# The second expert bias as a one-hot product in each block, and down weights as two neighbouring rows to a partition

### Which function is being tuned?

```python
def expert_block(args):
    xblk, e = args
    hh = xblk @ w1[e] + b1[e]                       # w1 (32, 1024, 2048)
    glu = jnp.minimum(hh[:, :D_FF], SWIGLU_LIMIT)
    lin = jnp.clip(hh[:, D_FF:], -SWIGLU_LIMIT, SWIGLU_LIMIT)
    act = glu * jax.nn.sigmoid(SWIGLU_ALPHA * glu) * (lin + 1.0)
    return act @ w2[e] + b2[e]                      # w2 (32, 1024, 1024)
...
y = jax.ops.segment_sum(yb * row_gate[:, None], row_tok, num_segments=t + 1)[:t]
```

### What was edited?

- Each block adds its second bias by two products of a one-hot matrix `sel2` with a table `bias2`, which holds the 32 rows of `b2` in high and low parts on 128 partitions. The dense gates' transposes, `bias_rows` and their four scatters go.
- ScalarE, no longer GpSimd, writes `sel` and `sel2`, after reading the expert's number into a register.
- The first bias enters after the fifth of eight pieces of `w1`, not before the first; in half blocks the product covers 64 rows.
- A piece of `w2` puts two neighbouring rows of 4 KB to a partition, not two rows that lie 128 apart; the transposes of the activations read every second column to match.

```diff
             def load_w2(e, i, j, k):
                 sp.wait_ge(e_lo, chunk(i, j) - ERAW + 1)
-                sp.dma_start(e_raw[raw_slot(i, j)].rearrange("p (a n) -> p a n", a=2),
-                             a["exp_w2"][one(e), k * 2 * P:(k + 1) * 2 * P, :].rearrange(
-                                 "o (a p) n -> p (o a) n", p=P)).then_inc(e_loaded[raw_slot(i, j)], 16)
+                sp.dma_start(e_raw[raw_slot(i, j)], a["exp_w2"][one(e), k * 2 * P:(k + 1) * 2 * P, :].rearrange(
+                    "o (p a) n -> p (o a n)", a=2)).then_inc(e_loaded[raw_slot(i, j)], 16)
...
-            def next_sel(i, e1, half):
-                pool.wait_ge(sel_used, i + 1)
-                hold()
-                to = sel_half[:, 0:H] if half else sel
-                pool.tensor_copy(to, cst[:, bass.ds(e1 + C_EYE3, 1)].broadcast_to((P, H if half else P))).then_inc(sel_ready, 1)
...
-            def add_bias_rows(t):
-                pool.wait_ge(gb_out, 2 * t + 2)
-                hold()
-                pool.indirect_dma_start(a["out"], bass.IndirectOffsetOnAxis(ap=lval[:, t * TOP_K, 0:1], axis=0),
-                                        bias_rows[t], None, bounds_check=L - 1, oob_is_err=False,
-                                        compute_op=ALU.add).then_inc(acc_init, 16)
-                pool.wait_ge(acc_init, 16 * t + 16)
-                hold()
...
+            def one_hot(to, i):
+                e = i if isinstance(i, int) and i < 2 else act.value_load(
+                    items_i[0:1, bass.ds(i + ITEMS, 1)], min_val=0, max_val=N_EXPERTS - 1)
+                col = slice(C_EYE3 + e, C_EYE3 + e + 1) if isinstance(e, int) else bass.ds(e + C_EYE3, 1)
+                return act.activation(to, cst[:, col].broadcast_to((P, P)), ACT.Copy)
+
+            def write_sel(i):
+                if not (isinstance(i, int) and i == 0):
+                    act.wait_ge(sel_used, i)
+                one_hot(sel, i).then_inc(sel_ready, 1)
+
+            def write_sel2(i):
+                if not (isinstance(i, int) and i == 0):
+                    act.wait_ge(sel2_used, i)
+                one_hot(sel2, i).then_inc(sel2_ready, 1)
...
                 for j in range(AHEAD, ESPL):
                     hi_e(i, j)
+                if not (isinstance(i, int) and i == 1):
+                    write_sel2(i - 1)
                 if half_b:
                     lower_y(i - 2)
                 act_high(i - 1, half_a)
                 for j in range(ESPL, MOE_N - 1):
                     hi_e(i, j)
+                write_sel(i + 1)
                 if half:
                     lower_up(i)
...
-                                            F(A_AC, 2, COL)[0:m, hf, c * P:(c + 1) * P], ident[0:m, 0:m])
+                                            F(A_AC, 2, 2, P, 2)[0:m, hf, c // 2, :, c % 2], ident[0:m, 0:m])
...
+            def add_bias(one_hot, o, part, table, half):
+                r = slice(part * H, part * H + H)
+                m = H if half else P
+                return mm(o[0:m, :], one_hot[r, 0:m], table[r], False, False, True)
...
             def up(i, half=False, between=None):
-                pe.wait_ge(sel_ready, i + 1)
...
-                if not late:
-                    add_bias()
...
+                    if kk == KH:
+                        pe.wait_ge(sel_ready, i + 1)
+                        hold()
+                        for b in range(4):
+                            last = add_bias(sel, ps[:, 2 + b, :], b // 2, bias[b % 2], half)
+                        last.then_inc(sel_used, 1)
...
             def down(i, at_i, half, chunks):
...
                     last.then_inc(e_used, 1)
+                    if k == 0:
+                        pe.wait_ge(sel2_ready, i + 1)
+                        hold()
+                        for c in range(2):
+                            last = add_bias(sel2, ps[:, 6 + c, :], c, bias2, half)
+                        last.then_inc(sel2_used, 1)
...
-            for t in range(LT):
-                last = pe.transpose(ps[0:N_EXPERTS, 7, t * P:(t + 1) * P], dense[:, t, 2:2 + N_EXPERTS], ident)
-            last.then_inc(route_step, 1)
...
-            def bias_part(kk):
...
-                for c in range(2):
-                    last = mm(ps[:, 6 + c, :], dense3[:, t * P:(t + 1) * P], b23[:, c * COL:(c + 1) * COL], True, True)
-                last.then_inc(gb_done, 1)
```

More of the change, by code:

```diff
@@ L318, in F @@
                 return v
-            names = "abc"[:len(shape)]
+            names = "abcd"[:len(shape)]
             return v.rearrange("p (%s) -> p %s" % (" ".join(names), " ".join(names)),
@@ L460, in build @@
         dense_ready = sem("dense_ready")
[L461 to L465, removed]
+        b2_hi = sem("b2_hi")
+        b2_lo = sem("b2_lo")
+        sel2_ready = sem("sel2_ready")
+        sel2_used = sem("sel2_used")
         glu_done = sem("glu_done")
@@ L473, in build @@
         y_added = sem("y_added")
-        b2_scaled = sem("b2_scaled")
         last_added = sem("last_added")
@@ L491, in build @@
         bias = [hh[0][:, 2, q, :] for q in range(2)]
-        sel, sel_half, fold = (hh[0][:, 2, 2, k * P:(k + 1) * P] for k in range(3))
+        sel, sel2, fold = (hh[0][:, 2, 2, k * P:(k + 1) * P] for k in range(3))
+        bias2 = hh[0][:, 2, 3, :]
         low_bank = [hh[1][H:P, 2, k, :] for k in range(KH)]
@@ L563, in build @@
             raw[:, RSLOTS - 1, :, :].rearrange("p k n -> p (k n)")[:, k * D:(k + 1) * D] for k in range(2)]
[L564 to L567, removed]
+        b2 = F(A_GAB, COL)
         q_high, k_high = yhi[:, 2:4, :], ylo[:, 2:4, :]
@@ L747, in _ @@
                 if t == LT - 1:
-                    sp.dma_start(b2, a["exp_b2"]).then_inc(b2_loaded, 16)
+                    for r in range(4):
+                        sp.dma_start(b2[32 * r:32 * r + 32, :],
+                                     a["exp_b2"][:, r // 2 * COL:(r // 2 + 1) * COL]).then_inc(b2_loaded, 16)
                 if t == 2:
@@ L880, in row_rstd @@
                 rstd(ss[:, t:t + 1], 1, D, Steps(pool, rstd_step, RET_HEADS + GROUPS * PD + t), out=rs[:, t:t + 1], m0=t).then_inc(n2_rstd, 1)
-            eye3 = cst[:, C_EYE3:C_EYE3 + N_EXPERTS]
             def list_tile(t, k0=0, k1=TOP_K):
@@ L899, in _ @@
             row_rstd(LT - 1)
-            pool.tensor_copy(sel, eye3[:, 0:1].broadcast_to((P, P))).then_inc(sel_ready, 1)
             list_tile(1, 0, 2)
@@ L975, in scatter, with item @@
                                         compute_op=ALU.add).then_inc(y_added, 16)
-            def item(i, half_b, half, half1, half2, buf_b, buf):
+            def item(i, half_b, half, half2, buf_b, buf):
                 place = place_of(i, half)
-                e1 = expert_of(i + 1)
                 place2 = place_of(i + 2, half2)
-                next_sel(i, e1, half1)
                 if not isinstance(i, int) or i > 1:
@@ L986, in item @@
                 rows_of(i, place, half, buf)
-            def add_bias_rows(t):
-                pool.wait_ge(gb_out, 2 * t + 2)
-                hold()
-                pool.indirect_dma_start(a["out"], bass.IndirectOffsetOnAxis(ap=lval[:, t * TOP_K, 0:1], axis=0),
-                                        bias_rows[t], None, bounds_check=L - 1, oob_is_err=False,
-                                        compute_op=ALU.add).then_inc(acc_init, 16)
-                pool.wait_ge(acc_init, 16 * t + 16)
-                hold()
             def item_at(i):
-                item(i, *(narrow(i + d) for d in (-2, 0, 1, 2)), i % 2, i % 2 if i < FIRST_LATE else None)
-            next_sel(0, 1, False)
+                item(i, *(narrow(i + d) for d in (-2, 0, 2)), i % 2, i % 2 if i < FIRST_LATE else None)
             place2 = place_of(2, True)
@@ L1006, in _ @@
             item_at(2)
-            for t in range(LT):
[L1008 to L1015, removed]
+            with pool.Fori(1, WIDE - 2) as p:
+                item(p * 2 + 1, False, False, False, 1, 1)
+                item(p * 2 + 2, True, True, True, 0, 0)
+            item_at(FIRST_LATE - 1)
             pool.sem_inc(pool_m, FIRST_LATE - 1)
@@ L1039, in last_rows @@
                                             oob_is_err=False, compute_op=ALU.add).then_inc(last_added, 16)
-            extra_blocks(pool, n_items, lambda i: item(i, True, True, True, True, None, None), last_rows)
+            extra_blocks(pool, n_items, lambda i: item(i, True, True, True, None, None), last_rows)
         @block.scalar
@@ L1478, in _ @@
                 act.activation(bias[q], bsrc[:, q * COL:(q + 1) * COL], ACT.Copy).then_inc(bias_hi, 1)
+            write_sel(0)
+            write_sel2(0)
             hi_e(0, 2)
@@ L1481, in _ @@
             hi_e(0, 3)
[L1482 to L1492, removed]
-                for c in range(2):
-                    act.activation(bias_rows[t][:, c * COL:(c + 1) * COL], ps[:, 6 + c, :],
-                                   ACT.Copy).then_inc(gb_out, 1)
-            for j in range(ESPL, FIRST - 1):
```

(35 more changed lines are left out.)

### What did one profiled run look like?

How to read it: one execution, slowest core, us unless ns; L and a number is a source line. 1 busy time by engine, 2 the same in 40 slices (tenths; PEclk the granted TensorE clock), 3 DMA queues, 4 the chain that set the end, 5 groups by cost and what they waited for, 6 DMA issues and landing times.

```text
span 2219.5 us, 29085 instructions
## 1 busy us (share of the span) xinstructions
PE 2127.0 (96%) x9979; PEld 1690.9 (76%) x9979; DVE 1741.7 (78%) x1670; ACT 1268.1 (57%) x1210; POOL 700.6 (32%) x331
## 2 busy tenths in 40 slices
PE   7999999999999999999999998999999999999996
PEld 3888888888887888788777776777677777777764
DVE  6756655655636866856889999999899989999996
ACT  6413222132223723732587787777788777888784
POOL 3000000000212023000523563557355425645465
PEclk9999999999999999999999999999999999999998
DMA  9322224132231021046699999999999999999994
GB/s 308 124 95 95 95 77 143 55 126 76 77 132 39 1 95 57 1 151 212 214 362 393 391 408 390 398 401 397 380 400 396 390 376 388 399 389 393 390 397 175
DMA packets 133190, 543.04 MB, mean 245 GB/s; under 512 B 13795, under 2 KB 22131, under 8 KB 99054
## 3 DMA queue, kind: packets, MB, share of 16 engines
q1 hardware_dynamic: 123192, 516.30, 60.1%
q0 software_dynamic: 9616, 21.39, 4.0%
q10 hardware_dynamic: 296, 4.21, 0.5%
HBM read 528.84 MB, written 21.92 MB: 248 GB/s over the span
## 4 chain that ended last, share of the span: by engine, by line
PE 71%; DVE 9%; DMA 8%; issue 6%; ACT 5%; POOL 0%; DVEq 0%; SPq 0%; ACTq 0%; POOLq 0%
PE ps L2448 68%; DMA raw<-in_exp_w 5%; DVE wlo L2189 3%; DVE hlo L2189 3%; ACT hhi L1390 2%; DMA ar<-in_exp_w 1%; PE ps L2795 1%; ACT whi L1390 1%; ACT hlo L1422 1%; DVE ylo L2343 1%; PE ps L3031 0%; DVE ar L2366 0%; DMA ar<-in_ctx 0%; DVE yhi L2312 0%; PE ps L3015 0%
## 5 line engine op out<-in xcount | busy, mean ns | idle before, releaser
L973 POOL DMA_INDIRECT out_x<-ar,cur x32 | 288.8, 9025 | 125.8 <-DVE ar L2366 82.9
L2189 DVE TENSOR_TENSOR hlo<-raw,hhi 128x2048 fp32r<-128x2048 f32 x132 | 300.0, 2287 | 26.5 <-ACT hhi L1390 26.1
L2448 PE MATMUL ps<-whi,yhi 128*128 128x512 f32 x800 | 290.3, 408 | 26.7 <-DVE wlo L2189 26.1
L2189 DVE TENSOR_TENSOR wlo<-raw,whi 128x2048 fp32r<-128x2048 f32 x132 | 297.4, 2280 | 2.1 <-ACT whi L1390 2.0
L1390 ACT ACTIVATE hhi<-raw 128x2048 fp32r<-128x2048 f32 x132 | 252.8, 1917 | 58.0 <-PE ps L2448 37.2
L2448 PE MATMUL ps<-hhi,yhi 128*128 128x512 f32 x800 | 280.7, 396 | 4.0 <-DVE hlo L2189 2.8
L1390 ACT ACTIVATE whi<-raw 128x2048 fp32r<-128x2048 f32 x132 | 248.8, 1918 | 49.8 <-PE ps L2448 43.4
L1550 DVE TENSOR_TENSOR wlo<-raw,whi 128x2048 fp32r<-128x2048 f32 x56 | 128.2, 2289 | 159.4 <-ACT whi L1052 159.4
L830 POOL TENSOR_SCALAR sm<-ss 128x8 f32<-128x8 f32 (+3 forms) x39 | 13.4, 344 | 754.4 <-ACT ar L1213 487.6
L2448 PE MATMUL ps<-whi,hhi 128*128 128x512 f32 x592 | 233.3, 394 | 0.0
L2448 PE MATMUL ps<-whi,hlo 128*128 128x512 f32 x592 | 230.8, 390 | 0.0
(11 more groups left out here) (391 smaller groups left out, 4528.5 us busy)
## 6 DMA issues: line engine op xcount, KB each, us to landing
raw<-in_exp_w SPq DMA_DIRECT2D x264, 1024.0 KB
ar<-in_exp_w SPq DMA_DIRECT2D x132, 1024.0 KB
raw<-in_w_in SPq DMA_DIRECT2D x44, 1024.0 KB, 4.9
raw<-in_w_mod SPq DMA_DIRECT2D x22, 1024.0 KB, 5.5
raw<-in_w_br_ret SPq DMA_DIRECT2D x8, 1024.0 KB, 5.2
ar<-in_x SPq DMA_DIRECT2D x8, 512.0 KB, 7.6
raw<-in_w_br_diff SPq DMA_DIRECT2D x4, 1024.0 KB, 5.1
raw<-in_w_out SPq DMA_DIRECT2D x4, 1024.0 KB, 10.8
```

The source lines that it names most:

```text
L973: pool.indirect_dma_start(a["out"], bass.IndirectOffsetOnAxis(ap=rows, axis=0), F(A_Y, D)[0:m], None, bounds_check=L - 1, oob_is_err=False ...
L2189: V.tensor_tensor(e_wlo[j % ESPL], e_raw[s], e_whi[j % ESPL].bitcast(F32), ALU.subtract).then_inc(e_lo, 1)
L2448: return pe.matmul(out, lhsT, rhs, start=start, stop=stop, skip_group_check=skip)
```

### What were the times without the change?

| | us |
|---|---|
| median of 3 runs | 2221.88 (2221.75 to 2224.52) |
| the profiled execution | 2221.55 |
| its span | 2219.5 |
| TensorE busy | 2127.0 (96%) |
| VectorE busy | 1741.7 (78%) |
| ScalarE busy | 1268.1 (57%) |
| GpSimd busy | 700.6 (32%) |

### Did it help?

The kernel needs nearly the same time, 0.43% more.

The kernel after takes 2233.38 us (median of 9 runs, 2229.84 to 2247.34) against 2222.83 us for the kernel before in the same runs: a ratio of 1.0043, 95% interval 1.0025 to 1.0060, so 0.4% slower. The profiled execution took 2233.38 us, with a span of 2231.6 us, 12.1 us more than before. The kernel before took either about 2222 us (seven of these nine runs, 28 of 58 beside the later experiments) or about 2231 us, and only an execution of the first kind was profiled, so the ratios move with that share and the profiles compare with the shorter time.

What follows compares the result with a forecast made beforehand. The prediction took VectorE, TensorE and the DMA queues, running almost level, to bound the blocks. Its terms, +10 and +5 us for added work, -6 and -5 us for removals, summed to +4 us: 2226 us, range 2206 to 2243 us.

Steps and rivals of the forecast that it cites:

- the forecast side: For the whole kernel: slower by over 0.2%, chance 0.44, against 0.22 for within 0.2% and 0.34 for faster.
- Pieces of 8 KB bring nothing: Down weights' transfer: 8 KB pieces should gain nothing, as the queue moved 397 GB/s with mostly 4 KB packets, 400 with 8 KB.
- Two products more per block, +10 us: TensorE, 33 blocks: two added bias matmuls cost 0.45 us a block, 15 us in all, about two thirds on the path.
- ScalarE's register loads and copies, +5 us: ScalarE, each block: one-hot work probably exceeds the 0.8 us idle before the wide Silu; other idle time absorbs the second pair.
- The work that prepared the second bias at the first block, -6 us: First block: eight products, eight evictions of 595 ns and four transposes leave, estimated to save 6 us.
- Four scatters, -5 us: DMA queue: four scatter-adds of 0.5 MB go, about 1.3 us of queue time each, together saving 5 us.
- The rival, that the DMA sets the pace and hides added work: Whole kernel: the never-empty DMA queue hides added work, only removals count, about 2211 us; no separate chance given.

### Why the prediction came near the time and not by its sum

The change made the kernel slower by 10.6 us (2222.8 to 2233.4 us), mainly because TensorE lost time in every pair of a wide block of 128 rows and a half block of 64 rows: 67.4 us, against 66.2 us for the kernel before when its four scatter-adds of the second bias were left out. Over 14 pairs that is 16.7 us. Three parts of the change cause it, each shown by undoing it alone: the first bias in the middle of a block, after which TensorE's clock fell in most half blocks (1.21 us in a pair), the transposes of the activations, which now read every second column (0.88 us), and the products of the second bias (0.44 us). The start of the stage added 7.6 us, and the scatters gave back 12.3 us over the same pairs; together 12.0 of the 12.1 us between the two profiled spans. The prediction was a sum of +4 us with 2226 us as the likeliest. The time was slower by over twice that; that it lay inside the range, and on the forecast side, is in part luck, as three costs were not counted (the moved first bias, the strided transposes, a held gather), others were mis-sized, and they made up for each other.

- **Pieces of 8 KB bring nothing: right as to packets, but half of the step was missing.** The weights flowed at 398 GB/s with 8 KB packets against 397 to 400 before. The step overlooked that the same edit makes the transposes read every second column. Their weight loads went from 140 to 206 ns, and with only the transposes put back the pair fell by 0.88 us, of which 0.47 us is the transposes' own time. That kernel took 2219.9 us, but its profile owes 7 us to a faster start that is not the transposes'.
- **Two products more per block, +10 us: about right in size, in part by luck.** Without them the span fell by 8.1 us and the median was 5 us lower. A group of two costs TensorE 0.47 us, near the 0.45 us of the prediction, which reckoned two full products one after the other; in fact the two start together, and the steps into and out of the group are longer (0.32 and 0.38 us against 0.23).
- **Moving the first bias was not counted at all.** It keeps its four products, so the prediction had no term for it. With them in front again the pair fell by 1.21 us and the span by 15.9 us, the largest effect of a single undoing on the pair: in front they filled part of a wait of TensorE for the fifth piece of `w1` of the half block; in the middle that wait grew from 1.7 to 2.3 us, the granted clock fell behind it in 11 of 14 half blocks, and these took 35.5 us in the mean instead of the 34.04 to 34.67 us of the other three. Why it did not fall in those, after the same wait, stays open.
- **ScalarE's register loads and copies, +5 us: wrong.** The copies take 290 ns, and ScalarE still idles 0.6 us before each wide Silu. With the one-hot matrices still written by ScalarE and the first bias in front, the pair was 66.18 us, no more than in the kernel before without its scatters.
- **The work that prepared the second bias at the first block, -6 us: mis-sized, and its removal had a cost.** Block 0 came 2.2 us earlier, but blocks 1 and 2 lost 9.8 us. Of these 7 us are the gather of block 1's rows, which GpSimd now issued 0.4 us ahead of VectorE's long subtractions and which was held 12.4 us; when it was not held, block 1 took 26.9 us and not 33.9. Where the other 2.7 us, in block 2, come from stays open.
- **Four scatters, -5 us: mis-sized.** Without them the kernel before lost 11.0 us of its span: they cost the blocks behind them 11.8 us, not 1.3 us of queue time each.
- **The rival, that the DMA sets the pace and hides added work, did not hold:** leaving out the two added products shortened the span by 8.1 us, and the DMA's share of the chain that ended last fell from 8 to 3%.

The undone parts sum to more than the whole loss (0.44, 1.21 and 0.88 us in a pair, against 1.19). They are not independent, as each undoing also lessened the falls of the clock: it fell in 11 of 14 half blocks of the kernel after, in 8 without the second products, in 6 with the transposes put back and in none with the first bias in front. Two different kernels reached a pair of 66.2 us, with VectorE busy for 191.8 to 194.3 of 200 us; that VectorE sets this floor is not shown.

### What carries over to other kernels?

Where engines run level, the place of an instruction counts like its number: small products ahead of a wait fill it, while behind it they leave the engine idle for longer, and here that went with a fall of the clock that cost more than the products (about 1.4 us against 0.76). An edit for the DMA's sake has to be costed at the consumer too, here a strided weight load. And when steps of VectorE are dropped or reordered, look at which instructions of GpSimd, indirect DMAs above all, then fall under long operations with two operands in SBUF.

### What did the runs show of the hardware?

- A weight load of 128 x 128 float32 took 140 ns from neighbouring columns and 206 ns from every second one.
- A product of 128 rows followed another after 0.23 us. Two products of 64 rows on the two row halves started within 0.01 us of each other, but the steps into, inside and out of a group of them were 0.32 to 0.38 us.
- TensorE's granted clock fell to its lower level behind most idle waits of 2.3 us (11 of 14 half blocks of the kernel after) and behind none of 1.7 us (14 half blocks with the first bias in front); a fall cost about 1.4 us. Three of the waits of 2.3 us had no fall behind them.
- An indirect gather of GpSimd was at its issue for 1.06 to 1.39 us when it started 0.5 to 2.3 us ahead of VectorE's long subtractions, and for 12.4 to 14.6 us when it started 0.4 us ahead of the first of six. A copy of 128x2 on GpSimd took 10.89 us under such subtractions.
- Down weights in 4 KB and in 8 KB packets moved at the same rate, 397 and 398 to 400 GB/s at full queue share.
